# Scan output stage: argument products in four row strips, and the two carried parts joined head by head on ScalarE and VectorE

### What does this kernel compute?

```python
a_cum = cumsum(da)
decay = exp(where(lower, a_cum[:, None] - a_cum[None, :], -inf))
y_diag = einsum(einsum(C, B) * decay, x * dt)            # inside the chunk
y_off  = einsum(C, exp(a_cum), state_before)             # carried into the chunk
y = y_forward + y_backward + d_skip * x
y = y * silu(z)                                          # the norm follows later
```

### What was edited?

The lines are kept in one scratch array. The operands of the four argument products move from rows 0 to 17 to four strips that begin at rows 0, 32, 64 and 96, one for each half and direction; the loads of the summed rows are issued once a chunk and no longer once a unit. ScalarE scales the forward part; VectorE then scales the backward part and adds the forward one, head by head, and GpSimd's sum of the two is gone. VectorE does this after the weighting of the next unit, not before.

```diff
-    RB = 4
+    STRIP = 32
+    STRIPS = [(half, d) for half in range(HALVES) for d in range(2)]
+    RB = 2
...
-        all_cum = own(st, nc, "y_all_cum", [P, RB, 2, HPG, P], F32R)
+        all_cum = own(st, nc, "y_all_cum", [P, RB, GROUPS, LANES, P], F32R)
...
-                    for part_, (src, lane) in enumerate(((cumrow, 0), (cumrow, 1), (logrow, 0), (logrow, 1))):
-                        row = 2 + LANES * part_
-                        sp.dma_start(own_cum[j][row:row + LANES].rearrange("r d q i -> r (d q) i").bitcast(F32),
-                                     src[n, lane].rearrange("(q r) i -> r q i", r=LANES)).then_inc(cum_in[j], 16)
+                    for a, (half, d) in enumerate(STRIPS):
+                        sp.dma_start(own_cum[j][STRIP * a + 2:STRIP * a + ROWS].bitcast(F32), strip_lines[n, half, d]).then_inc(cum_in[j], 16)
...
-                    pe.wait_ge(rows_in[u % RB], 32 * (u // RB) + 48)
-                    for half in range(HALVES):
-                        if u >= 1:
-                            pe.wait_ge(exps_made, HALVES * (u - 1) + half + 1)
-                        for d in range(2):
-                            mm = nc.tensor.matmul(arg_ps[:, half, d], own_cum[j][0:ROWS, d, HALVES * g + half, :],
-                                                  all_cum[0:ROWS, u % RB, d, LANES * half:LANES * half + LANES, :], start=True, stop=True)
-                        mm.then_inc(args_made, 1)
+                        pe.wait_ge(rows_in[n % RB], 128 * (n // RB) + 192)
+                    if u >= 1:
+                        pe.wait_ge(exps_made, HALVES * u)
+                    for a, (half, d) in enumerate(STRIPS):
+                        rows = slice(STRIP * a, STRIP * a + ROWS)
+                        mm = nc.tensor.matmul(arg_ps[:, half, d], own_cum[j][rows, g, :], all_cum[rows, n % RB, g], start=True, stop=True)
+                        if d == 1:
+                            mm.then_inc(args_made, 1)
...
-                def load_rows(u):
+                def load_rows(n):
+                    if n >= RB:
+                        act.wait_ge(args_made, HALVES * G * (n - RB + 1))
+                    for a, (half, d) in enumerate(STRIPS):
+                        for k in range(2):
+                            act.dma_start(all_cum[STRIP * a + k:STRIP * a + k + 1, n % RB].bitcast(F32), strip_cums[n, half, d, k:k + 1]).then_inc(rows_in[n % RB], 16)
...
-                        ins = nc.scalar.activation(part[:, u % 2, 1, cols], off_ps[:, 1, cols], ACT.Copy, scale=tab[:, j, ECUM, 1, col:col + 1])
-                    ins.then_inc(back_read, 1)
+                        ins = nc.scalar.activation(part[:, u % 2, 0, cols], off_ps[:, 0, cols], ACT.Copy, scale=tab[:, j, ECUM, 0, col:col + 1])
+                        if h % 4 == 3:
+                            ins.then_inc(front_read, 1)
...
-                        if u + RB < UNITS:
-                            load_rows(u + RB)
+                        if u % G == G - 1 and u // G + RB < LCHUNK:
+                            load_rows(u // G + RB)
...
-                    V.tensor_tensor(heads(part[:, u % 2, 0]), heads(off_ps[:, 0]), spread(tab[:, j, ECUM, 0, HPG * g:HPG * g + HPG]),
-                                    ALU.mult).then_inc(front_read, 1)
+                    for h in range(HPG):
+                        if h % 4 == 0:
+                            dve.wait_ge(front_read, 2 * u + h // 4 + 1)
+                        cols, col = slice(PDIM * h, PDIM * h + PDIM), HPG * g + h
+                        ins = V.scalar_tensor_tensor(part[:, u % 2, 1, cols], off_ps[:, 1, cols], tab[:, j, ECUM, 1, col:col + 1],
+                                                     part[:, u % 2, 0, cols], ALU.mult, ALU.add)
+                    ins.then_inc(back_read, 1)
...
                         merge(u + 1)
-                    scale_front(u)
-                    if u + 1 < UNITS:
                         if g == 0:
                             coefficients(n)
                         weigh(u + 1)
+                    add_back(u)
                     add_inside(u)
...
-                V.tensor_tensor(part[:, b, 0], part[:, b, 0], part[:, b, 1], ALU.add).then_inc(y_last, 1)
...
-                def add_carried(u):
-                    pool.wait_ge(front_read, u + 1)
-                    pool.wait_ge(back_read, u + 1)
-                    nc.gpsimd.tensor_tensor(part[:, u % 2, 0], part[:, u % 2, 0], part[:, u % 2, 1], ALU.add).then_inc(sum_step, 1)
```

More of the change, by code:

```diff
@@ L772, in load, with project_states_stage @@
         sp.dma_start(self.raw[:, :, KVH * HD:], wv[:, :, DT0:DT0 + 2 * HEADS]).then_inc(self.loaded, 16)
-def project_states_stage(s, hi, lo, ahead, zT, vT, xbcT, tabs, cumrow, logrow, before):
+def project_states_stage(s, hi, lo, ahead, zT, vT, xbcT, tabs, lines, before):
     nc = s.nc
@@ L810, in table, with turned_rows @@
             return space[:, at:at + NCHUNK * W].rearrange("p (c h) -> p c h", h=W)
-        def lines(j):
+        def turned_rows(j):
             return space[0:W, j * LCHUNK * P:(j + 1) * LCHUNK * P].bitcast(F32R).rearrange("p (c q) -> p c q", q=P)
@@ L817, in project_states_stage @@
         bias, alog, a = (space[:, 6 * NCHUNK * W + W * j:6 * NCHUNK * W + W * j + W] for j in range(3))
-        rows_hi, rows_lo, log_hi, log_lo = (lines(j) for j in range(4))
+        rows_hi, rows_lo, log_hi, log_lo = (turned_rows(j) for j in range(4))
         cum_ps, end_ps = add[:, 0:2], add[:, 2:4]
@@ L882, in store_tables @@
                     for part, lines_ in enumerate((rows_hi, rows_lo)):
-                        sp.dma_start(cumrow[:, part].rearrange("c n i -> n c i"), lines_.bitcast(F32)).then_inc(stored, 16)
+                        sp.dma_start(lines[:, part].rearrange("q r c i -> q r (c i)"), lines_.rearrange("n c i -> n (c i)").bitcast(F32)).then_inc(stored, 16)
                     sp.wait_ge(logs_copied, 2)
                     for part, lines_ in enumerate((log_hi, log_lo)):
-                        sp.dma_start(logrow[:, part].rearrange("c n i -> n c i"), lines_.bitcast(F32)).then_inc(stored, 16)
+                        sp.dma_start(lines[:, 2 + part].rearrange("q r c i -> q r (c i)"), lines_.rearrange("n c i -> n (c i)").bitcast(F32)).then_inc(stored, 16)
                 def store_state(k):
@@ L1206, in slot @@
         bc = view[:, 3 * D_INNER:3 * D_INNER + 1024].rearrange("p (a g q) -> p a g q", a=2, q=P)
-        cum = view[:, 3 * D_INNER + 1024:SLOT].bitcast(F32R).rearrange("p (d q i) -> p d q i", d=2, i=P)
+        cum = view[:, 3 * D_INNER + 1024:3 * D_INNER + 1024 + GROUPS * P].bitcast(F32R).rearrange("p (g i) -> p g i", i=P)
         return x, bc, before, cum
@@ L1241, in load, with scan_output_stage @@
             eng.dma_start(self.mask[1], s.masks[1]).then_inc(self.mask_in, 16)
-def scan_output_stage(s, later, early, qkH, qkL, xbcT, xbcF, zT, tabs, cumrow, logrow, before, yT):
+def scan_output_stage(s, later, early, qkH, qkL, xbcT, xbcF, zT, tabs, lines, before, yT):
     nc = s.nc
@@ L1252, in scan_output_stage @@
     ROWS = 2 + 4 * LANES
-    ONES = slice(0, 2)
-    QUADS = HEADS // LANES
+    STRIP = 32
+    STRIPS = [(half, d) for half in range(HALVES) for d in range(2)]
     NB = 3
@@ L1287, in scan_output_stage @@
         bf = xbcF.rearrange("(a g n) t -> n a g t", g=GROUPS, n=P)
+        strip_lines = lines.rearrange("(d g h) k r c i -> c h d (k r) g i", d=2, g=GROUPS, h=HALVES)
+        strip_cums = lines.rearrange("(d g h) k r c i -> c h d k g r i", d=2, g=GROUPS, h=HALVES)
         above = sq[:, 2, :].bitcast(U32).unsqueeze(1).to_broadcast([P, LANES, P])
@@ L1330, in store @@
                     else:
-                        sp.wait_ge(y_last, 3)
+                        sp.wait_ge(y_last, 2)
                     sp.sem_inc(carrier, 1)
@@ L1358, in exponents @@
                         if n < NB:
-                            pe.wait_ge(own_ones, n + 1)
+                            pe.wait_ge(own_ones, len(STRIPS) * (n + 1))
                         pe.wait_ge(cum_in[j], 64 * (n // NB) + 64)
-                    pe.wait_ge(rows_in[u % RB], 32 * (u // RB) + 48)
-                    for half in range(HALVES):
-                        if u >= 1:
-                            pe.wait_ge(exps_made, HALVES * (u - 1) + half + 1)
-                        for d in range(2):
-                            mm = nc.tensor.matmul(arg_ps[:, half, d], own_cum[j][0:ROWS, d, HALVES * g + half, :],
-                                                  all_cum[0:ROWS, u % RB, d, LANES * half:LANES * half + LANES, :], start=True, stop=True)
-                        mm.then_inc(args_made, 1)
+                        pe.wait_ge(rows_in[n % RB], 128 * (n // RB) + 192)
[6 more added lines that the diff above has]
+                            mm.then_inc(args_made, 1)
                 def carried(u):
@@ L1372, in carried @@
                     if u >= 1:
-                        pe.wait_ge(front_read, u)
```

(53 more changed lines are left out.)

### What does the profiler show before the change?

The page is one execution under the profiler, slowest core; times in us unless marked ns, Lnnn a source line. Parts: engine busy times, 40 slices in busy tenths (PEclk is TensorE's granted clock), DMA queues, the critical chain, the costliest instruction groups (busy, mean ns, idle before and its releaser), DMA issues. The chain is left out here.

```text
span 2681.0 us, 32789 instructions
## 1 busy us (share of the span) xinstructions
PE 2448.7 (91%) x12804; PEld 1996.5 (74%) x12804; DVE 1710.4 (64%) x1828; ACT 1090.6 (41%) x1363; POOL 466.5 (17%) x378
## 2 busy tenths in 40 slices
PE   7899999999999997998999879998982999999993
PEld 2788888887798785666666579997761788888882
DVE  5555555544245764685665467664665799999996
ACT  3333332221131112452333444433331677777772
POOL 0000010021003423792000000001433011111112
PEclk8899999999999998896999979998985999999996
DMA  5222234776337867996335199987335799999994
GB/s 221 77 78 80 74 116 119 184 242 222 109 115 262 300 219 215 315 277 151 62 77 111 41 258 257 255 229 231 117 110 221 296 383 403 403 398 395 396 376 141
DMA packets 359955, 572.12 MB, mean 213 GB/s; under 512 B 24973, under 2 KB 269165, under 8 KB 336449
## 3 DMA queue, kind: packets, MB, share of 16 engines
q1 hardware_dynamic: 328226, 464.99, 52.1%
q0 software_dynamic: 23376, 97.36, 11.3%
q10 hardware_dynamic: 8216, 7.90, 1.2%
HBM read 460.19 MB, written 104.49 MB: 211 GB/s over the span
## 5 line engine op out<-in xcount | busy, mean ns | idle before, releaser
L2714 DVE TENSOR_TENSOR e_wlo<-e_w,e_whi 128x2048 fp32r<-128x2048 f32 x188 | 425.6, 2289 | 43.9 <-ACT e_whi L2663 42.6
L2663 ACT CAST e_whi<-e_w 128x2048 fp32r<-128x2048 f32 x192 | 365.3, 1909 | 125.3 <-PE e_gu L2840 84.1
L460 PE MATMUL f_lat<-h_hi,w_hi 128*128 128x512 f32 x800 | 253.9, 399 | 8.0 <-DVE w_lo L611 8.0
L460 PE MATMUL f_lat<-h_lo,w_hi 128*128 128x512 f32 x800 | 251.2, 395 | 0.0
L460 PE MATMUL f_lat<-h_hi,w_lo 128*128 128x512 f32 x800 | 251.1, 395 | 0.0
L2174 PE MATMUL b_acc<-b_hi,b_whi 128*128 128x256 f32 x768 | 219.0, 285 | 8.3 <-issue 8.3
L2174 PE MATMUL b_acc<-b_lo,b_whi 128*128 128x256 f32 x768 | 218.3, 284 | 0.0
L2174 PE MATMUL b_acc<-b_hi,b_wlo 128*128 128x256 f32 x768 | 218.3, 284 | 0.0
L611 DVE TENSOR_TENSOR w_lo<-w_raw,w_hi 128x1024 fp32r<-128x1024 f32 x50 | 61.2, 1225 | 171.7 <-ACT w_hi L530 171.7
L460 PEld LDWEIGHTS f_lat<-h_hi,w_hi 128*128 128x128 f32 x800 | 137.9, 189 | 38.2 <-DVE w_lo L611 8.6
L1839 DVE CUSTOM_DVE_ANT_0 a_a_ps<-a_a_ps,shared 128x640 f32<-128x640 f32 x128 | 106.5, 833 | 87.6 <-PE a_a_ps L1728 83.0
(11 more groups left out here) (374 smaller groups left out, 5434.5 us busy)
## 6 DMA issues: line engine op xcount, KB each, us to landing
e_w<-in_w_gate_up SPq DMA_DIRECT2D x128, 1024.0 KB, 10.8
e_w<-in_w_down SPq DMA_DIRECT2D x64, 1024.0 KB, 9.4
w_raw<-in_w_in SPq DMA_DIRECT2D x50, 512.0 KB, 4.0
t_space<-xbcT POOLq DMA_DIRECT2D x18, 1280.0 KB, 6.4
before<-t_space SPq DMA_DIRECT2D x16, 1024.0 KB, 4.5
shared<-before SPq DMA_DIRECT2D x64, 256.0 KB, 6.2
l_w<-in_w_ssd_br SPq DMA_DIRECT2D x20, 768.0 KB, 6.9
xbcT<-t_out POOLq DMA_DIRECT2D x20, 640.0 KB, 4.4
```

The lines of the kernel that those rows point to most:

```text
L460: mm = nc.tensor.matmul(o, weights[:, b, k, :], part[:, k, a:a + n], start=(k == 0 and n_pass == 0), stop=(k == KT - 1 and n_pass == 2))
L2663: nc.scalar.copy(whi[:, slot % SPLIT], w[:, slot]).then_inc(w_hi, 1)
L2714: V.tensor_tensor(wlo[:, slot % SPLIT], w[:, slot], whi[:, slot % SPLIT].bitcast(F32), ALU.subtract).then_inc(w_split, 1)
```

### How fast was the old version?

| what | value |
| --- | --- |
| median of 3 runs | 2687.65 us (2684.84 to 2689.04) |
| span of the profiled execution | 2681.0 us |
| first and last argument product of the stage, starts | 1040.1 and 1209.8 us |
| argument products, 1048 to 1215 us | 37.0 us busy, x120, mean 427 ns |
| carried products, same stretch | 65.4 us busy, x124 |
| inside products, same stretch | 61.2 us busy, x496 |
| the sum of the carried parts on GpSimd | 38.0 us busy, x30, mean 1266 ns |
| ScalarE's scaling of the backward part | 54.2 us busy, x248, mean 332 ns |
| DMA share, 1170 to 1215 us | 1.01 |

### What did the forecast say?

VectorE was to bound the scan's output stage at 5.2 us a unit for 5.40, about 5 us over 31 units; with a 1.05 us sum saved at the end, some 6 us in all: 2681.5 us, range 2672 to 2696.

### Did it help?

Slower: a run takes 0.52% more time than it did.

The changed kernel took 2700.95 us (median of 4 runs, 2696.68 to 2702.38) against 2687.14 us for the kernel before (4 runs): ratio 1.0052, 95% interval 1.0039 to 1.0064. It is slower by 13.8 us.

The account below looks back on a forecast made before the run.

Parts of the forecast that it names:

- VectorE takes over from TensorE and GpSimd: Scan's output stage: VectorE becomes the bound, going from merges straight to weighting, about 2.0 us with the hand-over.
- The sum of VectorE's unit: Scan unit on VectorE: 2.0 + 1.13 + 1.25 + 0.6 = 5.0 us, 5.2 with the coefficients' average 0.2.
- The 5.40 us a unit: Average scan unit before, from VectorE's first to last scaling start over 31 steps; 5.2 against it saves about 5 us.
- The strongest way to the other side: VectorE's eight small operations cost 0.22 us each, not 0.15; unit 5.75 us, kernel about 2698 us; slower given 0.21.
- The last sum saved: End of the scan's output stage: one VectorE sum of 1.05 us goes.

### Why was the prediction wrong?

The kernel lost 13.8 us where a gain of 6 was forecast. The change puts VectorE in TensorE's place as the bound of the scan loop, at 21.9 us a chunk for 20.5, and TensorE, which now waits in most units, ran part of the loop at half clock (granted clock 0.86 for 1.00 from 1110 to 1220 us). The new join of the carried parts alone took 2692.1 us (+5.7), the row strips alone 2686.2 (-0.2), both 2701.0 (+13.8), each against the kernel before as measured beside it.

- That VectorE takes over from TensorE and GpSimd, since the new order sends it from the merges straight to the weighting: right. The kernel with the new join and no strips has the same unit of 5.22 us at full clock, with 0.66 us of waiting for the exponentials.
- The sum of VectorE's unit, 5.0 us and 5.2 with the coefficients: too small. The merge to the weighting took 1.95 us, the weighting 1.14 and the inside sum 0.60, as forecast; the eight joins took 1.53 us and not 1.25, 0.19 each and not 0.15, which makes 31 x 0.28 = 8.7 us over the loop. The estimate came from a 128x32 operation with plain operands, and nothing in the profile of before had a small operation with a scalar column and a PSUM source. A chunk's first unit took 6.26. So three units at 5.22 and one at 6.26 make 21.9 us, 5.48 a unit.
- The 5.40 us a unit that this was compared with: too large, and as much of the miss as the joins. It is an average over the whole loop of before, with one unit of 11.0 us that waited for the store of y and some 14 us of half clock behind it, a stall that both kernels keep. An undisturbed chunk of before took 6.13, 6.38, 3.68 and 4.35 us, 20.5 in all, 5.13 a unit. Even the forecast 5.2 us was no gain on that: 31 x 0.27 = 8.4 us of the forecast rest on the average, and either this or the joins alone would have taken the gain away. (By its own figures the forecast's step from 5.40 to 5.2 over 31 units is 6 us and not 5, which changes nothing.) Over the 31 steps from first to last merge VectorE's bound alone (24 at 5.22 and 7 at 6.26 us, less 31 at 5.13) makes some 10 us of the 17.8 that the loop grew.
- What slack on TensorE does: not in the forecast at all. It was counted as free. In the changed kernel TensorE waits 2.1 us in a chunk's first unit and 1.07 in the second and third; the granted clock from 1110 to 1220 us is 0.86 where it was 1.00 before, and a unit with a stretch at half clock takes 5.6 to 6.9 us for 5.22. With four heads' inside products made twice in each unit, more work and nothing else changed, the clock was 0.97 and the kernel took 2695.5 us, 5.4 less; with all of them made twice only in each chunk's last unit the clock was 0.94 and the time 2697.3. The intervals of these two and of the changed kernel overlap in part, but clock, loop time (180.8 and 182.7 us for 186.1) and median all move the same way. The Trainium skill, "TensorE: Matmul & The Clock Gate", section "Part 1: The HAM clock gate", says that the default state is throttled and activity releases the throttle; the runs that differ in added work alone agree, as the clock rose from 0.86 to 0.94 and 0.97. Busy time alone doesn't order the kernels: over the same 110 us the clock was 1.00, 0.97 and 0.95 with TensorE busy for 106.1, 105.3 and 104.2 us (before, more work in each unit, new join alone), but 0.93 at 101.3 (strips alone), 0.93 at 97.1 (join in one operation) and 0.86 at 97.7 (the changed kernel).
- The strips alone show the same price without the new join: at full clock they shorten a chunk from 20.5 to 19.2 us, but in most chunks a fall of the clock makes it 20.8 again.
- The strongest way to the other side, small operations at 0.22 us each for 2698 us: near in its time, but only in part by its own way. They cost 0.19. With the join made in one operation the kernel still took 2691.8 us, 5.4 over the one of before: then merges, exponentials and ScalarE's eight scalings, one behind the other, hold the unit at 4.91 us.
- The last sum saved: right in kind. From the last merge to attention's first product it took 13.6 us for 16.8. The stage's start gave 2.0 us of it back: each issue of a row load took 609 ns for 272, eight stand in one clump, and the first argument product waited for a load issued behind them. Up to the first merge the stage took 16.1 us before, 16.7 with the new join alone, and 17.8 to 18.3 in every run with the strips.

What stays open: how the 8 us that the loop lost beyond VectorE's bound divide exactly between low clock and stall, since both mix behind the store of y, and whether a better order for VectorE would pay. Taking the inside sum into VectorE's gap gave single units of 4.7 us but 2717 us in all (one run of four 2699). In a chunk's first unit there is no gap, and one small VectorE operation there ran into one of GpSimd and took 1.29 us for 0.19; that unit took 7.2 us, TensorE waited 2.9 us, and a unit of 8.0 us at half clock stood behind five of the six waits.

### What carries over to other kernels?

Compare a new unit with an undisturbed unit of before, stretch by stretch, and not with the loop's average, in which a stall that stays is hidden. When two engines are nearly full and a change relieves both, write out the third engine's whole turn, gaps included, and the chain through the fourth right behind it, before any gain is counted. Slack on TensorE isn't always free: here, in a loop that VectorE held, less TensorE work came with a lower clock and a slower loop. A wait that stands in one unit only is best checked against a unit without the suspected cause: here the last chunk, which has no row loads to issue, showed that late exponentials weren't what held the slow units.

### What did the runs show of the hardware?

- Four argument products of 18 rows in four row strips took 0.50 us for 1.19 on the same rows, while the duration of one rose from 392 to 494 ns (medians).
- With a wait of TensorE of 2.9 us once a chunk the clock went to half at each of six waits, five times for about 14 us; where the longest waits in a chunk were 1.07 us, the falls lasted 3 to 4 us, and two more came behind waits of 0.74 us at most.
- A load of one partition in sixteen pieces of 512 bytes took 609 ns to issue from ScalarE, one of two partitions with one 4 KB run each 272 ns. With eight in a row the exponentials behind them started up to 2.9 us after their merge, for 0.8 where none stood ahead of them; the weighting, which has the coefficients ahead of it there, was held by this for at most 0.5 us.
- Eight VectorE operations of 128x64 with a scalar column and a PSUM source step at 0.19 us, against 0.66 us for one of 128x512.
- One VectorE operation of 128x32, SBUF operands alone, took 0.19 us in all 49 cases over the eight traces in which no GpSimd operation was running as it started, and 0.97 to 1.30 us in the 15 in which one was; in these it ended 0.05 us or so after the GpSimd operation.
